# Six banks for the chunk outputs, and modulation matmuls spread over the mixing sub-layer

**Trace summary.** The page is one execution under the profiler, slowest core; times in us unless marked ns, Lnnn a source line. Parts: engine busy times, 40 slices in busy tenths (PEclk is TensorE's granted clock), DMA queues, the critical chain, the costliest instruction groups (busy, mean ns, idle before and its releaser), DMA issues.

```text
span 1850.4 us, 33440 instructions
## 1 busy us (share of the span) xinstructions
PE 1760.4 (95%) x13287; PEld 1635.3 (88%) x13287; DVE 1184.1 (64%) x3089; ACT 681.3 (37%) x1212; POOL 689.1 (37%) x585
## 2 busy tenths in 40 slices
PE   5997888999999999999999999999999999999996
PEld 2984578799999999999999999988888888888895
DVE  8996944079994677777766760256666666666663
ACT  2331333233333444444444444333333333333333
POOL 1200012335446333333333334466555545555200
PEclk8999989999999999999999999999999999999998
DMA  8545422658888788888888787689988889888831
GB/s 289 137 75 204 158 85 69 228 142 241 243 239 242 221 240 249 246 249 256 258 242 252 243 246 244 240 297 364 341 318 316 316 316 336 327 317 315 297 127 46
DMA packets 305708, 442.72 MB, mean 239 GB/s; under 512 B 24753, under 2 KB 221537, under 8 KB 303505
## 3 DMA queue, kind: packets, MB, share of 16 engines
q1 hardware_dynamic: 280416, 366.35, 62.3%
q0 software_dynamic: 25136, 74.24, 11.2%
HBM read 377.37 MB, written 130.25 MB: 274 GB/s over the span
## 4 chain that ended last, share of the span: by engine, by line
PE 91%; DVE 3%; DMA 3%; ACT 2%; issue 1%; POOL 0%; DVEq 0%; SPq 0%; POOLq 0%; ACTq 0%
PE ps L1844 40%; PE ps L1872 28%; PE ps L1587 8%; PE ps L1833 5%; PE ps L1823 3%; DMA raw<-in_w_ada 2%; PE ps L1542 1%; PE ps L1559 1%; PE ps L1761 1%; DVE rstd L1057 1%; DMA v_rows_ring<-v_rows,v_row_index 1%; PE ps L1745 1%; PE ps L1620 1%; PE ps L1792 0%; PE ps L1666 0%
## 5 line engine op out<-in xcount | busy, mean ns | idle before, releaser
L1844 PE MATMUL ps<-h,hl 128*128 128x256 f32 (+1 forms) x6144 | 823.7, 288 | 1.4 <-DVE sc L1318 1.4
L1844 PEld LDWEIGHTS ps<-h,hl 128*128 128x128 f32 x6144 | 761.8, 189 | 1.6 <-DVE sc L1318 1.6
L823 ACT ACTIVATE hl<-raw 128x512 fp32r<-128x512 f32 x512 | 322.4, 630 | 720.3 <-PE ps L1844 475.9
L1872 PEld LDWEIGHTS ps<-WH,hl 128*128 128x128 f32 x3072 | 531.7, 188 | 30.3 <-issue 28.5
L1872 PE MATMUL ps<-WH,hl 128*128 128x384 f32 x3072 | 545.1, 338 | 1.3 <-ACT actr L856 1.3
L621 POOL TENSOR_TENSOR hl<-raw,hl 128x512 fp32r<-128x512 f32 x260 | 352.0, 1355 | 498.2 <-ACT hl L823 498.1
L1498 DVE TENSOR_TENSOR hl<-raw,hl 128x512 fp32r<-128x512 f32 x252 | 174.6, 693 | 232.1 <-ACT hl L823 232.0
L1427 DVE TENSOR_SCALAR ohA<-ps,selT 128x128 f32<-128x128 f32 x384 | 134.1, 349 | 146.2 <-PE ps L1833 133.5
L638 POOL DMA_INDIRECT v_rows_ring<-v_rows,v_row_index x136 | 129.1, 949 | 202.9 <-PE ps L1823 170.5
L629 POOL DMA_INDIRECT gathered_act<-act_spill,act_index x136 | 152.6, 1122 | 43.5 <-issue 41.3
L1428 DVE TENSOR_SCALAR ohB<-ps,selT 128x128 f32<-128x128 f32 x384 | 154.7, 403 | 0.0
(11 more groups left out here) (281 smaller groups left out, 1299.9 us busy)
## 6 DMA issues: line engine op xcount, KB each, us to landing
raw<-in_u SPq DMA_DIRECT2D x128, 512.0 KB, 6.4
v_rows<-in_v SPq DMA_DIRECT2D x128, 512.0 KB, 5.8
raw<-in_v SPq DMA_DIRECT2D x128, 512.0 KB, 5.3
act_spill<-actr SPq DMA_DIRECT2D x128, 260.0 KB, 2.9
raw<-in_w_ada SPq DMA_DIRECT2D x64, 512.0 KB, 4.6
gate_spill<-stage SPq DMA_DIRECT2D x24, 1024.0 KB, 7.5
hring<-act_spill SPq DMA_DIRECT2D x128, 192.0 KB, 4.0
gbp<-gate_spill SPq DMA_DIRECT2D x16, 1536.0 KB, 7.3
```

The source lines that it names most:

```text
L823: act.activation(hl[:, n % 2, 0, c], raw[:, n % NRAW, c], ACT.Copy).then_inc(s_whi, 1)
L1844: last = pe.matmul(ps[:, 2 * (m % 2) + h, 0:b - a], hl[:, m % 2, w, q * P:(q + 1) * P], h2[:, r, q, a:b], start=q == 0 and (w, r) == (0, 0 ...
L1872: last = pe.matmul(ps[:, mm % 2, 0:ND], hl[:, mm % 2, w, j * P:(j + 1) * P], WHL[b % 2][:, r, j, :], start=j == 0 and (w, r) == (0, 0), st ...
```

**Starting point.**

| | before |
|---|---|
| median of 3 runs | 1853.5 us (1851.95 to 1853.55) |
| the profiled execution: its time, its span | 1852.28 us, 1850.4 us |
| granted TensorE clock, mean | 0.983 |
| TensorE busy (matmul) | 1760.4 us, 95% of the span |
| VectorE, ScalarE, GpSimd busy | 1184.1, 681.3, 689.1 us |
| chain that ended last | TensorE 91%, VectorE 3%, DMA 3%, ScalarE 2% |

**Task.**

```python
sh1, sc1, g1, sh2, sc2, g2 = split(silu(c) @ w_ada + b_ada, 6)
h = rms_norm(x, norm1_g) * (1 + sc1) + sh1
z = h @ w_in                                   # 1024 -> 512 (a) + 512 (gate) + 512 (u)
hc = causal_depthwise_conv(a * sigmoid(gate))  # width 31
hc = silu(layer_norm(hc))
y = s5_scan(u)                                 # 32 groups, 64 complex states each
hs = gelu(y) * sigmoid(gelu(y) @ w_glu)
x = x + g1 * (concat(hc, hs) @ w_out)
h2 = rms_norm(x, norm2_g) * (1 + sc2) + sh2
x = x + g2 * peer_ffn(h2, w_q, keys, u, v)     # 16 of 16384 experts in each of 8 heads
shf, scf = split(silu(c) @ w_ada_final + b_ada_final, 2)
y = rms_norm(x, final_g) * (1 + scf) + shf
```

**Change tried.** The chunk outputs of four groups use banks 0 to 5 in place of all eight (the fourth group uses the first one's again, so a quarter of the direct products waits for its GELU), which leaves banks 6 and 7 free for modulations. The second pair's rows are multiplied within the input projection and the chunk matrices; its use on VectorE moves behind S. The third pair's rows are spread from there to the GLU; w_out's tiles follow all of them in the stream, and their first two splits move behind the gates. The GLU weights are loaded by GpSimd's queue. The high part of the normed convolution rows is copied by ScalarE. Three rows of the fourth pair precede the query projection. The first expert product waits for one score copy less. Cut to its core:

```diff
 STREAM = (ada(0, 0, KD) + tiles_of("in", 8, 9, 10, 11, 0, 4, 1, 5, 2, 6, 3, 7)
-          + ada(1, 0, KD) + tiles_of("out", 0, 1)
-          + ada(2, 0, KD) + tiles_of("out", 2, 3, 4, 5, 6, 7)
-          + tiles_of("q", 0, 1) + ada(3, 0, 2)
-          + [tile for f in range(2, KD) for tile in tiles_of("q", f) + ada(3, f, f + 1)])
+          + ada(1, 0, KD) + ada(2, 0, KD) + tiles_of("out", 0, 1, 2, 3, 4, 5, 6, 7)
+          + tiles_of("q", 0, 1) + ada(3, 0, 3)
+          + [tile for f in range(2, KD - 1) for tile in tiles_of("q", f) + ada(3, f + 1, f + 2)]
+          + tiles_of("q", KD - 1))
+        CHUNK_BANKS = ((0, 3), (1, 4), (2, 5), (0, 3))
+        GLU_BANKS = ((1, 2), (0, 3))
...
@@ sync (removed), gpsimd (added)
-                if n == FIRST["out"]:
-                    sp.wait_ge(s_cpj, 1)
-                    for w in range(CT):
-                        sp.dma_start(h1[:, CT + w, 0:CC], dr["w_glu"][w]).then_inc(s_gw, 16)
+            pool.wait_ge(s_cpj, 1)
+            for w in range(CT):
+                pool.dma_start(h1[:, CT + w, 0:CC], dr["w_glu"][w]).then_inc(s_gw, 16)
@@ scalar
+            split_hi(FSP["in"], hlm)
...
-                if k == 0:
-                    split_hi(FSP["in"], hlm)
-                if k == 4:
+                if k == 6:
                     split_hi(FSP["in"] + 1, hlm)
...
-            split_hi(FSP["out"], hlm)
-            split_hi(FSP["out"] + 1, hlm)
             for t in range(CT):
                 act.wait_ge(s_glu, t + 1)
...
                 last.then_inc(s_gsig, 1)
+            split_hi(FSP["out"], hlm)
+            split_hi(FSP["out"] + 1, hlm)
...
+                act.wait_ge(s_hcm, t + 1)
+                act.activation(rhi[:, t, :], mixin[:, t, :], ACT.Copy).then_inc(s_rh, 1)
@@ vector
-                if q == 1:
+                if q == 0:
                     split_lo(FSP["in"])
-                if q == 6:
+                if q == 7:
                     split_lo(FSP["in"] + 1)
...
-            modulations(1)
...
+            modulations(1)
             conv_taps(AFTER_SCAN, tuple(range(CT)))
-            split_lo(FSP["out"])
-            split_lo(FSP["out"] + 1)
             for t in range(CT):
                 dve.wait_ge(s_gsig, t + 1)
...
-            conv_taps(5, tuple(range(CT)))
+            conv_taps(3, tuple(range(CT)))
+            split_lo(FSP["out"])
+            split_lo(FSP["out"] + 1)
...
-                dve.wait_ge(s_hcm, t + 1)
-                dve.tensor_copy(rhi[:, t, :], mixin[:, t, :]).then_inc(s_rh, 1)
@@ tensor
-                if q % 4 == 3:
-                    modulation_rows(0, 2 + q // 4, 3 + q // 4)
-            modulation_rows(0, 4, KD)
+                if q % 2 == 1:
+                    modulation_rows(0, 2 + q // 2, 3 + q // 2)
+            modulation_rows(0, 6, KD)
...
+            def second_modulations(t):
+
+                if t >= 10:
+                    modulation_rows(1, t - 10, t - 9)
+
-            split_dense("in", hlm, (rhi, h1lo), None, s_win)
+            split_dense("in", hlm, (rhi, h1lo), None, s_win, second_modulations)
+            PAIR_AT = {4: 2, 8: 3, 14: 6, 17: 7}
...
+                    if w == 16:
+                        modulation_rows(1, 5, 6)
...
                     chunk_inputs()
-                    modulation_rows(1, 0, 2)
+                    modulation_rows(1, 4, 5)
                     pe.wait_ge(s_Ve, 6)
                     conv_partial_sums()
+                if e in (4, 8, 14, 17):
+                    modulation_rows(1, PAIR_AT[e], PAIR_AT[e] + 1)
...
-                if e == 15:
-                    modulation_rows(1, 2, 3)
...
-            modulation_rows(1, 3, 5)
...
-            pe.wait_ge(s_Ve, 6)
-            direct_chunks(0, 0, ST)
-            modulation_rows(1, 5, KD)
-            direct_chunks(1, 0, ST // 2)
+            direct_chunks(0, 0, 3 * ST // 4)
             pe.wait_ge(s_cve, 1)
             modulation_columns(1)
-            pe.wait_ge(s_mods, 2)
-            direct_chunks(1, ST // 2, ST)
+            modulation_rows(2, 0, 2)
+            direct_chunks(1, 0, 3 * ST // 4)
+            modulation_rows(2, 2, 3)
             pe.wait_ge(s_S, 1)
...
             for t in range(ST):
+                if t == 3 * ST // 4:
+                    pe.wait_ge(s_z, 1)
+                    direct_chunks(0, t, ST)
+                    direct_chunks(1, t, ST)
...
             y_rows(CT - 1)
+            modulation_rows(2, 3, 5)
             pe.wait_ge(s_gw, 16 * CT)
-            pe.wait_ge(s_z, 2)
+            pe.wait_ge(s_z, 3)
...
-            modulation_rows(2, 0, KD - 1)
+            modulation_rows(2, 5, KD)
             order = (CP, 0, 1, 2)
             column_sums(lambda q: cv[:, order[q], :], CT,
                         lambda q: (s_cve, 1) if order[q] == CP else (s_cv, tiles_tapped[order[q]]), False)
-            modulation_rows(2, KD - 1, KD)
...
-            split_dense("q", hl, (h2[:, 0], h2[:, 1]), s_qe, s_q, lambda t: modulation_rows(3, t + 1 if t else 0, min(t + 2, KD)))
+            modulation_rows(3, 0, 3)
+            split_dense("q", hl, (h2[:, 0], h2[:, 1]), s_qe, s_q,
+                        lambda t: modulation_rows(3, t + 2, t + 3) if 0 < t < KD - 2 else None)
...
@@ chosen_d
+                pe.wait_ge(s_scd, NTT)
...
-            pe.wait_ge(s_scd, NTT)
+            pe.wait_ge(s_scd, NTT - 1)
```

More of the change, by code:

```diff
@@ L759, in chunk_outputs @@
                 act.activation(Ysb[:, b].rearrange("p i (g h q) -> p g h i q", h=2, q=SQ)[:, :, g2],
-                               ps[0:NC + TS, 4 * g2 + b, :].rearrange("p (g i q) -> p g i q", g=4, i=L),
+                               ps[0:NC + TS, CHUNK_BANKS[b][g2], :].rearrange("p (g i q) -> p g i q", g=4, i=L),
                                ACT.Copy).then_inc(s_Ye, 1)
@@ L766, in gelu_y @@
                     act.activation(yT[:, t, h * 256:(h + 1) * 256].rearrange("p (i c) -> p i c", i=4),
-                                   ps[:, 4 * h + t, 0:4 * (NC + TS)].rearrange("p (i c) -> p i c", i=4)[:, :, 0:NC],
+                                   ps[:, CHUNK_BANKS[t][h], 0:4 * (NC + TS)].rearrange("p (i c) -> p i c", i=4)[:, :, 0:NC],
                                    ACT.Gelu_apprx_tanh)
-                act.activation(yT[:, t, TP:T], ps[:, t, NC:NC + TS], ACT.Gelu_apprx_tanh).then_inc(s_z, 1)
+                act.activation(yT[:, t, TP:T], ps[:, CHUNK_BANKS[t][0], NC:NC + TS], ACT.Gelu_apprx_tanh).then_inc(s_z, 1)
             for t in range(CT):
@@ L781, in _ @@
                 for h, (a, b) in enumerate(HALVES):
-                    last = act.activation(uT[:, t, a:b], ps[:, 2 * (t % 2) + h, 0:b - a], ACT.Sigmoid)
+                    last = act.activation(uT[:, t, a:b], ps[:, GLU_BANKS[t % 2][h], 0:b - a], ACT.Sigmoid)
                 last.then_inc(s_gsig, 1)
+            split_hi(FSP["out"], hlm)
+            split_hi(FSP["out"] + 1, hlm)
             act.wait_ge(s_hsm, CT)
@@ L1256, in _ @@
             dve.wait_ge(s_rstd, RSTD["conv"])
-            def conv_split(t):
-                dve.wait_ge(s_hcm, t + 1)
-                dve.tensor_copy(rhi[:, t, :], mixin[:, t, :]).then_inc(s_rh, 1)
-                rows_lo(t, t + 2)
             for t in range(CT):
@@ L1267, in _ @@
                 if t:
-                    conv_split(t - 1)
-            conv_split(CT - 1)
+                    rows_lo(t - 1, t + 1)
+            rows_lo(CT - 1, CT + 1)
             a1 = [PW[:, a, :, 1:2].broadcast_to([P, ST, TS]) for a in (0, 1)]
@@ L1535, in modulation_rows @@
                     if q == 0:
-                        after(pe, s_mods, pair)
+                        after(pe, s_ade, pair)
                     for c in range(2):
@@ L1548, in modulation_columns @@
                 pe.wait_ge(s_ade, pair + 1)
+                after(pe, s_mods, pair)
                 for j in range(4):
@@ L1708, in _ @@
             pe.wait_ge(s_prepe, 20)
-            modulation_rows(1, 3, 5)
             def chunk_out(t, g):
-                return ps[0:NC + TS, 4 * g + t // 4, (t % 4) * P:(t % 4 + 1) * P]
+                return ps[0:NC + TS, CHUNK_BANKS[t // 4][g], (t % 4) * P:(t % 4 + 1) * P]
             def direct_chunks(g, first, last_):
@@ L1737, in y_rows @@
                     c = (i % 4) * (NC + TS)
-                    last = pe.transpose(ps[:, 4 * (i // 4) + t, c:c + n], Ysb[0:n, t, i, :], ident[0:n, 0:n])
+                    last = pe.transpose(ps[:, CHUNK_BANKS[t][i // 4], c:c + n], Ysb[0:n, t, i, :], ident[0:n, 0:n])
                 last.then_inc(s_yt, 1)
             for t in range(ST):
+                if t == 3 * ST // 4:
+                    pe.wait_ge(s_z, 1)
+                    direct_chunks(0, t, ST)
+                    direct_chunks(1, t, ST)
                 for a in range(2):
@@ L1757, in _ @@
                 for q in range(CT):
-                    if w == 0 and q >= 2:
-                        pe.wait_ge(s_z, q + 1)
+                    if w == 0 and q == CT - 1:
+                        pe.wait_ge(s_z, CT)
```

(4 more changed lines are left out.)

**Effect.** Change in run time: -0.42%.

The changed kernel takes 1846.02 us, the median of 5 runs (1843.57 to 1846.7); the kernel before, beside it, 1853.5 us (1851.95 to 1854.0). The ratio is 0.9958, 95% interval 0.9944 to 0.9973: 7.5 us less, where 16.5 were forecast and 1845 was the top of the range.

What follows compares the result with a forecast made beforehand. TensorE, busy 95% of the span, was taken as the bound, so waits removed ahead of its dense matmuls shift all that follows. Terms 3 + 3 + 1 + 1 + 6.5 + 1.4, about 16 us of 1853.5, gave 1837 us, range 1826 to 1845.

Steps and rivals of the forecast that it cites:

- The query projection and the score copy: Fourth-modulation rows fill the second norm's wait, their 5.49 us weight wait goes: 6.5 us; first product freed from score copy: 1.4.
- S near 168: State scan on VectorE: without the 17.58 us idle for the second modulations, S is ready near 168 us, not 183.70.
- The state products some 9 us earlier: TensorE's products after the scan: expected to come some 9 us earlier once S is ready near 168 us.
- The first gate near 196: First GLU gate on VectorE: used near 196 us instead of 201.59, behind two third-modulation rows, with VectorE idling some 12 us.
- The taps end 3 us earlier: Convolution taps on VectorE: end only about 3 us earlier, with two weight splits of 2.35 us now behind the gates.
- The column sums, 3 us: Convolution norm's four sums, 5.41 us from 232.34: all but the last tile summed while the taps run, saving 3 us.
- The ScalarE copy of the normed rows, 1 us: Convolution norm: copying the normed rows on ScalarE was expected to give about 1 us.
- The earlier first weight split, about 1 us: First weight split: doing it earlier was expected to give about 1 us.
- The rival of late GLU weights: GLU weights in GpSimd's queue land late, holding GLU, gates and taps some 20 us: 1858 us; chance of slower 0.03.

Runs made afterwards that it cites:

- the end of the change alone: Kernel before with only three fourth-modulation rows ahead of the query projection, its stream order, and one score-copy wait less: 1846.62 us beside 1852.31, ratio 0.9969.

**Why the prediction was right in direction and half the size.**

The change makes the kernel 7.5 us faster, 1853.5 to 1846.02. **The main cause is the fourth modulation pair's new place, with the score copy that is no longer waited for.** Three rows of that pair now run while TensorE waits for the second norm, and the wait for their weights inside the query projection is gone: the stretch from the query projection's start to the first expert product fell from 72.1 to 63.7 us. With those edits alone the old kernel took 1846.62 us beside 1852.31, a ratio of 0.9969 (0.9953 to 0.9984); with them put back, the rest of the change gave 1.001 (1.0001 to 1.002). The two edits, the rows' place and the score copy, were not run apart. As it stands, everything that the title names, six banks and modulations spread over the mixing sub-layer, was worth nothing in time.

The forecast added up 8 us ahead of the query projection and 7.9 from there on. The second part came, at 8.4. The first went the other way: the query projection started 3.1 us later. In the steps below, S is the state of every chunk that the scan leaves for the chunk outputs, a tap is one of VectorE's multiplications for the convolution, and a gate is its product that ends the GLU of one tile.

- *The query projection and the score copy, forecast 6.5 + 1.4 us.* Right in size, 7.1 and 1.4 in the traces, but in part by luck. The forecast took away a wait of 5.49 us for weights. That is the chain's time for the load, and TensorE worked on through most of it: it stood idle for 2.40 us (2.17 and 0.23). The rest is the three rows' own 4.0 us, and 1.2 us by which the first 96 matmul records of the projection ran shorter (13.53 to 12.35): behind the 7.3 us wait they had begun at a granted clock of 0.50, and now they begin at 0.85. A new wait of 0.7 us, for GpSimd's split, goes off. One flaw: TensorE waited for the weights of the third row and was done with it at 317.6, where the norm would have let it start about 0.7 us earlier (by the 8.5 us that passed before the change from the start of the last column sum to the projection).
- *S near 168, 15 us earlier.* Right: 168.85.
- *The state products some 9 us earlier.* Half: 4.2. A row of the third modulations stood in front of them; the chain shows 7.1 us for its weights, of which TensorE stood idle for 2.9. With that row taken away the first gate came 2.6 us earlier, and the time was no better (1846.77 us).
- *The first gate near 196.* It came at 199.8, 1.8 us earlier instead of 5.6, and VectorE idled 14.2 us, not 12.
- *The taps end 3 us earlier.* **This step failed.** They ended 1.6 us later. The gate came 3.8 us later than forecast, and the way from it to the last tap, with the same 39 taps, took 34.0 us where it had taken 30.6: 2.35 us are the two weight splits, which were forecast, and about 1 us is waits, which were not. The splits now wait for output weights, which come through the ring behind all of the third modulations, and the low rows behind them wait for a copy that ScalarE makes behind its own halves of those splits. An earlier gate did not help: where it came 2.6 us earlier, the first split still started at 218.26 us, beside 217.81. With the splits and the low rows behind the taps the last tap ended 4.1 us earlier and the kernel took 1841.77 us, ratio 0.9928.
- *The column sums, 3 us.* **This step failed as well; it put the clock at nothing.** From the last tap to the mean's use on VectorE it was 5.66 us and is 4.00, so 1.7 of the 3 us came; with the taps 1.6 us later, the mean was subtracted at 240.2 us in both kernels. Two tiles, not one, were open at the end, since the last taps alternate between them; and TensorE, idle 13.8 us in front of them, came to them at half speed. Its granted clock was 0.50 from 230 to 240 us, the level of 1.2 GHz, and the four matmuls took 3.84 us, where four such at a clock of 0.91 took 2.20 in another run. The sums of the squares behind them took 6.54 us where they had taken 3.89, at a clock of 0.50 to 0.63 in place of 1.00. These 2.65 us were in no term of the forecast, and are most of the 3.1 us. With 12 us of extra matmuls put into the wait the clock was 1.00 under them and 0.55 under the sums behind them; 1.4 us of the trace came back, and no time that could be told from the change's. In the Trainium skill, "TensorE: Matmul & The Clock Gate", section "What's actually happening", the throttled state is the default and activity releases it. The trace agrees, at 0.50 behind the wait of 13.8 us and 1.00 under the extra matmuls.
- *The ScalarE copy of the normed rows, 1 us.* From the norm's square root to the last low row the trace has 8.8 us before and 8.7 after: nothing. The copies left VectorE, but each row now passes through two ScalarE instructions.
- *The earlier first weight split, about 1 us.* The steady part of the input projection started 1.6 us earlier (63.41 to 61.82), and two rows of the second pair behind its last tiles took 2.0 us there; the stage behind it began at 122.23 us, beside 121.65. Nothing was left.
- *The rival of late GLU weights.* It did not happen: they are issued at 166.6 us and landed in 3.5 us in the median, and TensorE shows no wait for them. In the Trainium skill, "DMA: Bandwidth & Descriptors", section "Issuing engines are not separate DMA queues", a transfer uses the same 16 engines whoever issues it. No row here shows which engines carried these four, only that SyncE's ring went on beside them.

The deeper error is one of reading. The forecast saw that VectorE "still owns the taps" and that it would idle some 12 us, and took the early S for lost. It was not lost by need: with 44 taps in place of 24 ahead of the gates, one constant, the kernel took 1832.08 us, ratio 0.9894 (0.987 to 0.9917), about 12 us less than the change.

What stays open: how the 3.1 us by which the query projection starts later divides between the slow clock of the sums (2.65 us by the squares' time), GpSimd's split of the third output tile behind the state's stores (TensorE waited 0.9 us for it) and the row ahead of the projection (0.7 us) was not tried part by part. Whether more taps would pay in the old kernel too, put into the 17.58 us in which VectorE waited for the second modulations, was not tried; so the 12 us are not shown to need the early S. That the first modulations' new order helps where their weights land late, as they did in one execution of the old order, is only argued.

**What to carry to other kernels.**

When a wait goes away on an engine that runs in program order, look at what it does next and at whose signal that ends: if a fixed portion of its own work stands ahead of another engine's handoff, the time turns into a wait there, and the portion must grow with it. Work that waits for a load should stand behind work that is ready, above all where a ring now delivers that load later. A short burst of matmuls behind a wait has to be priced at the clock that it will be granted: here eight matmuls took 3.89 us at 1.00 and 6.54 at 0.50 to 0.63. And a load's time in the chain is not a wait: how long the engine stood idle is read from its own timeline, here 2.40 us of 5.49.

**What the runs showed of the hardware that was not expected.**

In the run with 12 us of extra matmuls put ahead of the last sums, TensorE waited 2.88 us behind them. The granted clock was still 1.00 in that wait and 0.55 under the four fp32 matmuls of about 256 columns (the trace's eight records) that followed: they took 3.57 us, little less than the 3.84 behind a wait of 13.8, where four such had taken 2.20 ahead of the dense stretch. The kernel before had met this too. Behind rows of modulations with short waits between them, the last of 2.25 us, and a clock of 1.00, its eight matmuls of the mean began at 0.54 (232.3 to 235.0 us) and took 5.41 us; another execution of that order, in the run with the end of the change alone, had 1.00 throughout and took 3.72.

And the clock's loss reaches further than the wait: the sums of the squares, 3 us after those of the mean, still took 5.3 to 6.6 us in the changed kernel and its variants, but 3.9 in the old order, at a clock of 1.00, where rows of modulations ran on both sides of the sums of the mean.
